# Delta-rule output gates: fp32 products inside the inverses, or fp32r products behind the HGRN queries

## The diff under test

The gate units leave the inverses. Their products are made after the HGRN queries with the three-product scheme of the other projections, and silu writes straight to the place where they are used. The DRAM store and reload go away. Loads are reordered so that the query weights come before the gate weights.

```diff
-    LOADS += [(_l, "gate", _i) for _i in range(2)] + [(_l, "hq", _i) for _i in range(2)] + [(_l, "hf", _i) for _i in range(4)]
+    LOADS += [(_l, "hq", _i) for _i in range(2)] + [(_l, "gate", _i) for _i in range(2)] + [(_l, "hf", _i) for _i in range(4)]
...
-                    if (what, i) == ("hf", 1):
...
-                        sp.dma_start(GT[:, :, lo_of(l):], gates_held[l][:, :, lo_of(l):]).then_inc(gates_back, 16)
...
-                def gate_products(u, k):
...
-                    if lo == 0:
-                        mm(ps[:, 7, CTX:2 * CTX], w, Hm[:, k, 0:CTX], start=(k == 0), stop=(k == KB - 1))
-                    last = mm(ps[:, 6, :], w, Hm[:, k, CTX:TOK], start=(k == 0), stop=(k == KB - 1))
...
-                gate_steps = [(u, k) for u in range(4) for k in range(KB)]
-                step_ends = [2, 4, 6, 8, 10] + [10 + 14 * p // 12 for p in range(1, 13)] + [27, 30, 32, 32]
...
-                        gate_work(4 * g + t)
...
-                        gate_work(4 * g + 2 + t)
...
                 gemm_parts(l, "hq", 1, [2, 3], p_high, p_low, lo)
                 for u in range(4):
+                    dst = free_pair(l, "gate", u)
+                    pe.wait_ge(gate_low_ready, 2 * l + u // 2 + 1)
+                    high, low = (z.rearrange("p (k n) -> p k n", k=KB) for z in (gate_part_high(u // 2), ring_r[:, slot(l, "gate", u // 2), :]))
+                    for k in range(KB):
+                        last = products(dst, high, low, k, slice(128 * (u % 2), 128 * (u % 2) + 128), p_high, p_low, lo)
+                    last.then_inc(gemm_out, 1)
+                for u in range(4):
                     sum_squares(l, "grms", u, 1, ones, lo)
...
-                for u in range(3):
-                    hold_gate(u)
...
-                    if t == 0:
-                        hold_gate(3)
...
+                def gate_high_part(i):
+
+                    n = LOADS.index((l, "gate", i))
+                    act.wait_ge(w_in_s[n % NSLOT], landed(n))
+                    af(gate_part_high(i), ring[:, n % NSLOT, :], ACT.Copy).then_inc(gate_high_ready, 1)
+                gate_high_part(0)
                 for u in range(4):
                     copied(l, "hq", u, af(HQ[:, u, lo:], tokens(finished(l, "hq", u), lo), ACT.Copy, scale=128 ** -0.5))
-                    if u % 2 == 1:
-                        proj_high_part(l, 9 + u // 2)
+                    if u == 1:
+                        gate_high_part(1)
+                proj_high_part(l, 9)
+                for u in range(4):
+                    copied(l, "gate", u, af(GT[:, u, lo:], tokens(finished(l, "gate", u), lo), ACT.Silu, bias=zero_col))
+                    if u == 1:
+                        proj_high_part(l, 10)
...
+                for i in range(2):
+                    dve.wait_ge(gate_high_ready, 2 * l + i + 1)
+                    at = slot(l, "gate", i)
+                    v.tensor_tensor(ring_r[:, at, :], ring[:, at, :], gate_part_high(i), ALU.subtract).then_inc(gate_low_ready, 1)
                 proj_low_part(l, 9)
                 proj_low_part(l, 10)
-                dve.wait_ge(gates_back, 16 * (l + 1))
+                dve.wait_ge(gemm_evac, number(UNITS, l, "gate", 3) + 1)
```

More of the change, by code:

```diff
@@ L59 @@
          + [("l2", i) for i in range(4)] + [("qkv", 10)] + [("l2", i) for i in range(4, 8)] + [("qkv", 11)]
-         + [("gate", i) for i in range(4)] + [("hq", i) for i in range(4)] + [("grms", i) for i in range(4)]
+         + [("hq", i) for i in range(4)] + [("gate", i) for i in range(4)] + [("grms", i) for i in range(4)]
          + [("hf", i) for i in range(8)] + [("hi", i) for i in range(NC)]
@@ L352, in trunk_program @@
         decays_kept = nc.dram_tensor("decays_kept", [DEPTH * 48 * 128], f32, kind="Internal").ap()
-        gates_held = nc.dram_tensor("gates_held", [DEPTH, 128, 4, TOK], f32, kind="Internal").ap()
-        gates_kept, gates_back = [sem(f"gates_kept{i}") for i in range(2)], sem("gates_back")
+        gate_high_ready, gate_low_ready = sem("gate_high_ready"), sem("gate_low_ready")
         k_done = sem("k_done")
@@ L480, in trunk_program, with gate_part_high @@
         GT = blocks(6)
-        def gate_stage(u):
-            return Sf[:, TOK * (u % 2):TOK * (u % 2 + 1)]
+        def gate_part_high(i):
+            return R_r[:, 4 if i == 0 else 2, 0:2048]
         def ada_held(p):
@@ L1016, in token_rows @@
                         pe.wait_ge(ada_read, 2 * l + 1)
-                        pe.wait_ge(gemm_evac, number(UNITS, l, "gate", 3) + 1)
                     if i >= 2:
@@ L1025, in _ @@
                 ada_finish(first + 2 * ADA_GDN[l] - 2, first)
-                def gate_products(u, k):
[L1029 to L1033, removed]
-                    if lo == 0:
-                        mm(ps[:, 7, CTX:2 * CTX], w, Hm[:, k, 0:CTX], start=(k == 0), stop=(k == KB - 1))
-                    last = mm(ps[:, 6, :], w, Hm[:, k, CTX:TOK], start=(k == 0), stop=(k == KB - 1))
-                    if k == KB - 1:
-                        last.then_inc(gemm_out, 1)
-                gate_steps = [(u, k) for u in range(4) for k in range(KB)]
-                step_ends = [2, 4, 6, 8, 10] + [10 + 14 * p // 12 for p in range(1, 13)] + [27, 30, 32, 32]
-                def gate_work(p):
-                    for u, k in gate_steps[step_ends[p]:step_ends[p + 1]]:
-                        gate_products(u, k)
                 pe.wait_ge(p1_done, base + NC)
-                for u, k in gate_steps[:step_ends[0]]:
-                    gate_products(u, k)
                 for g, size in enumerate(SIZES):
@@ L1829, in _ @@
                 act.wait_ge(rows_kept, 16 * (l + 1))
-                for kept_sem in gates_kept:
-                    act.wait_ge(kept_sem, 32 * (l + 1))
                 proj_high_part(l, 7)
```

## What the kernel has to compute

```python
zx = split_cols(hx @ w_in_l, IN_SIZES)      # q, k, v, GATE, b, a, ..., HGRN q, f, f, i, gate
zc = split_cols(hc @ w_in_l, IN_SIZES)
...
def readout(o, gate):                       # o: the delta rule's output, both directions summed
    y = rms_norm(o, norm_g) * jax.nn.silu(gate.reshape(b, l, GDN_HEADS, GDN_DV))
    return y.reshape(b, l, GDN_HEADS * GDN_DV)
```

```python
t_inv = triangular_solve(eye + lower, eye, left_side=True, lower=True, unit_diagonal=True)
```

## Where the time went without the edit

| what | value |
|---|---|
| time, median of 3 runs | 2374.14 us (2368.24 to 2375.33) |
| span of the profiled execution | 2368.1 us |
| busy TensorE / VectorE / ScalarE / GpSimd | 96% / 50% / 36% / 9% |
| layer 0, first gate step to first corner | 214.36 to 296.68 us |
| layer 1, first gate step to first corner | 1513.0 to 1592.0 us |
| GpSimd on queries and masks, layer 0 | 227.65 to 259.97 us, behind a DMA issued at 213.97 us |
| TensorE busy between 466 and 500 us, second half of the HGRN queries and after | 33.01 of 34 us |

### One profiled run, no edit

One profiled execution on the slowest core, in us unless ns is written; L12 is line 12 of the kernel. 1 busy time (PEld: TensorE's weight loads), 2 busy tenths in 40 slices (PEclk: granted clock), 3 DMA queues, 4 the chain that ended last, 5 costly groups with the idle time before them and its releaser, 6 DMA issues.

```text
span 2368.1 us, 43207 instructions
## 1 busy us (share of the span) xinstructions
PE 2273.0 (96%) x19352; PEld 1826.2 (77%) x19352; DVE 1184.7 (50%) x1864; ACT 860.0 (36%) x1242; POOL 219.4 (9%) x204
## 2 busy tenths in 40 slices
PE   7999899999999999999999899989999999999998
PEld 5876598876668788888888587559785579888886
DVE  4674353287463642424234577436348446443454
ACT  5362134225463422121223536232324455222333
POOL 3013410000210100000000101321000201000000
PEclk9999999989999999999999999999999999999999
DMA  8218101234301122121212222710212301332321
GB/s 316 63 57 271 58 23 43 70 105 130 116 1 42 40 80 67 59 71 54 72 54 72 89 63 71 256 53 27 64 55 69 118 19 54 107 107 89 102 94 54
DMA packets 161119, 198.44 MB, mean 84 GB/s; under 512 B 18294, under 2 KB 129368, under 8 KB 160295
## 3 DMA queue, kind: packets, MB, share of 16 engines
q1 hardware_dynamic: 155536, 186.25, 24.4%
q10 hardware_dynamic: 4695, 9.05, 1.1%
q0 software_dynamic: 704, 0.37, 0.2%
HBM read 184.60 MB, written 11.06 MB: 83 GB/s over the span
## 4 chain that ended last, share of the span: by engine, by line
PE 87%; DVE 6%; ACT 4%; issue 2%; DMA 0%; POOL 0%; DVEq 0%; ACTq 0%
PE ps L1488 35%; PE ps L819 16%; PE ps L1422 5%; PE ps L1036 3%; PE ps L912 2%; PE ps L1366 2%; PE ps L853 2%; PE ps L1461 2%; PE ps L1175 1%; PE ps L797 1%; PE ps L1193 1%; PE ps L806 1%; PE ps L1379 1%; PE ps L1396 1%; PE ps L997 1%
## 5 line engine op out<-in xcount | busy, mean ns | idle before, releaser
L1488 PE MATMUL ps<-region_r 128*128 128x512 f32 (+1 forms) x1536 | 376.3, 353 | 0.0
L1488 PEld LDWEIGHTS ps<-region_r 128*128 128x128 f32 x1536 | 270.6, 188 | 40.8
L1488 PE MATMUL ps<-region_r,weights_r 128*128 128x512 f32 (+1 forms) x768 | 229.5, 353 | 0.0
L2062 DVE TENSOR_TENSOR weights_r<-weights,region_r 128x2048 fp32r<-128x2048 f32 x62 | 141.9, 2288 | 119.8 <-ACT region_r L1604 119.7
L1488 PE MATMUL ps<-mixed_r,weights_r 128*128 128x512 f32 (+1 forms) x672 | 200.9, 353 | 0.0
L1488 PE MATMUL ps<-modulated_r,region_r 128*128 128x256 f32 (+1 forms) x624 | 186.6, 353 | 0.0
L1488 PE MATMUL ps<-mixed_r,region_r 128*128 128x256 f32 (+1 forms) x624 | 186.5, 353 | 0.0
L1488 PEld LDWEIGHTS ps<-region_r,weights_r 128*128 128x128 f32 x768 | 144.3, 188 | 20.5
L2002 ACT ACTIVATE region<-ps,cst 128x768 f32<-128x768 f32 (+1 forms) x64 | 50.2, 795 | 299.0 <-PE ps L1488 281.1
L2565 DVE TENSOR_TENSOR region_r<-region 128x768 fp32r<-128x768 f32 (+1 forms) x64 | 52.7, 824 | 198.2 <-ACT region L2002 198.2
L1488 PEld LDWEIGHTS ps<-mixed_r,weights_r 128*128 128x128 f32 x672 | 126.3, 188 | 18.1
(11 more groups left out here) (412 smaller groups left out, 4750.4 us busy)
## 6 DMA issues: line engine op xcount, KB each, us to landing
weights<-in_w_mlp SPq DMA_DIRECT2D x64, 1024.0 KB, 5.6
weights<-in_w_ada SPq DMA_DIRECT2D x40, 1024.0 KB, 5.2
weights<-in_w_in SPq DMA_DIRECT2D x34, 1024.0 KB, 5.2
region<-in_w_ada SPq DMA_DIRECT2D x8, 1024.0 KB, 17.1
weights<-in_w_out SPq DMA_DIRECT2D x8, 1024.0 KB, 6.6
x_kept<-residual SPq DMA_DIRECT2D x2, 3072.0 KB, 12.8
region<-decays_kept ACTq DMA_DIRECT2D x4, 1536.0 KB, 11.6
residual<-x_kept SPq DMA_DIRECT2D x2, 3072.0 KB, 10.2
```

The source lines that it names most:

```text
L1488: last = mm(dst[:, CTX + a:CTX + b], w[:, k, m], r[:, a:b], start=(k == 0 and r is r_low), stop=(k == KB - 1 and w is low))
L2062: v.tensor_tensor(ring_r[:, at, :], ring[:, at, :], mlp_high(j), ALU.subtract).then_inc(w_low_ready, 1)
```

## Expected

The prediction took TensorE to set the pace of the inverses: 65 us given back against 55.5 us added, -9.5 us, with 3 to 4 us put back for the clock, gives 2368 us, range 2354 to 2386.

## Measured

The kernel now needs 1.5% more time.

The change makes the kernel slower: 2409.12 us (2406.72 to 2413.62) against 2374.73 us for the kernel before (medians of four runs each), a ratio of 1.0147 with a 95% interval of 1.0131 to 1.0164. The profiled execution's span went from 2368.1 to 2404.9 us, 36.8 us more.

The account below looks back on a forecast made before the run.

Parts of the forecast that it names:

- The new products: Behind the HGRN queries: 32 steps of three products, 34 us in layer 0, 21 to 22 in layer 1, 55.5 added.
- An fp32 gate step: In the inverses before the change: 1.28 us in layer 0, two thirds in layer 1; 41 and 27 us, 68 in all.
- the time given back: From taking the gates out of the inverses: 32 us in layer 0 and 33 in layer 1, 65 in all.
- 6 to 8 us of waits between engines: In each layer's inverses without filler: new waits over five levels, a level about 5 us against 3.8 us of products.
- instruction gaps of 1 to 3 us: In the inverses: no longer absorbed once the filler is gone; counted with the clock at 3 to 4 us.
- One term: Layer 1's inverses: 33 us taken off, beside 27 us of gates and 6 to 8 us of new waits.
- More of the inverses at the low clock level: Inverses and first corners without filler: more at the low level; 3 to 4 us put back, instruction gaps included.
- The rival that the prediction named: Inverses: small products alone don't hold the clock, 20 phases take 1.5 not 1.0 us, only 48 us return, 2382 us.
- GpSimd's copies of the diagonals: Layer 0: 3.5 us of copies follow queries and masks ending near 260 us; corners not before about 264, against 296.7.
- The stage of layer 1: Inverses of layer 1 before the change: read as lasting 79.0 us, against 82.3 for layer 0.

## Afterwards

### Why the prediction was wrong

The prediction was 2368 us, 6 us faster than the kernel before; the kernel took 2409.12 us, 1.47% slower than 2374.73. The main cause: TensorE runs the inverses at the pace of its instruction stream, about 3.5 us for each block of 256 instructions. The gate products there had mostly filled time in which it would have stood idle between such blocks. Taking them out, 68 us by the prediction's count, gave back only 19.8 us (15.4 in layer 0 and 4.4 in layer 1), while the fp32r products behind the HGRN queries cost 53.0 us.

In what follows a stage is the inverses of one layer, up to the first corner product (the first of the 64x64 products behind them). A phase is one round of small products in it, 96 matmul records, and a level is four phases. "issue" is idle time for which the profile names no engine.

- The new products were to cost 55.5 us, at 0.355 us a product over 768 tokens, with the conversions of the weights hidden. That was right: 32.6 and 20.4 us. With only a quarter of these products the kernel took 2376.83 us, level with the kernel before.
- An fp32 gate step was to cost 1.28 us in layer 0 and two thirds of it in layer 1, 68 us for all. The trace of the kernel before bears the size out, if a little low: where steps follow each other they start 1.29 us apart (278.17 and 279.46 us), and one alone between two phases takes 1.49. What failed is the next step.
- The step that failed is the time given back. The prediction put a level without gates at about 5 us, from 3.8 us of products and a little waiting for the other engines, and took 65 us off the two stages. A level of the kernel after takes 10.6 to 10.9 us (the second to fourth begin at 229.62, 240.26 and 250.90 us, the fifth at 261.81). TensorE runs 128 matmul records, mostly stands idle for 1.5 to 1.8 us with nothing in the trace to release it, and runs the next 128; these levels have 384 records and so three blocks of 3.5 us. In the kernel before the same three levels took 11.0, 15.3 and 11.8 us with four or five gate steps in each. The gates were not free in all places, but 41 us of them made the stage of layer 0 only 14.6 us longer, and 27 us made that of layer 1 3.8 us longer.
- The prediction replaced the gates by 6 to 8 us of waits between engines in each layer. Those are small: VectorE held TensorE up for 3.7 us in layer 0. Idle time with no releaser, "issue", was 28.2 us there and 31.1 us in layer 1, against 6.4 and 8.1 us in the kernel before. The prediction saw instruction gaps of 1 to 3 us and put them, together with the clock, at 3 to 4 us. They were the pace of the stage: 2021 records are 15.8 blocks, and at 3.5 us 55 of 65.5 us.
- One term did not follow from the prediction's own numbers. It took 33 us off layer 1, where it counted 27 us of gates and 6 to 8 us of new waits, which leaves 19 to 21. With that the sum would have been 51 to 53 us given back against 55.5 added, a kernel 2.5 to 4.5 us slower before anything for the clock. The measured 4.4 us are far below this too, so the main error is the one above.
- More of the inverses at the low clock level was right, and more than foreseen, a mean grant of 0.51 and 0.50 against 0.96 and 0.94. It was not the cause. With one fp32 filler product behind each phase the grant rose to 0.85 and 0.87, and the stages stayed at 65.6 and 64.9 us, the time at 2407.0 us. The rival that the prediction named, phases of 1.5 us on a low clock and 2382 us, had the right side and the right length of a phase's products (94 records in 1.48 us), but the wrong mechanism and too small a size.
- GpSimd's copies of the diagonals, for which the corner products wait, were taken as the bound for the corners of layer 0, about 264 us. The bound is real but was not reached: the corners started at 279.1 us. With half the small products left out they started at 264.8 us, released by GpSimd.
- A slip in reading hid a hint. The stage of layer 1 was taken to end at 1592.0 us, the start of the last of the second corner products, where the first corner product starts at 1582.1. So layer 1, with 27 us of gates, took 69.1 us and not 79.0, against 80.1 for layer 0 with 41. The kernel after takes 65.5 and 65.3: without gates the two layers are equally long, and the gates of layer 1 had cost almost nothing.

That blocks of instructions are what binds rests on changing their number. 2560 more small records a layer, with nothing waiting for them, added 40 packets on the instruction queue and 146.3 us, 3.66 us a block, where their own work is 77 us at most. With half the small products left out, the time fell by 32.5 us, and in layer 1 the stage took 39.1 us at a clock of 0.56. What sets the 3.5 us of a block is open. Data traffic does not, in the quiet part: with the 2560 added records a layer blocks came every 3.69 us while data moved at 5 GB/s. At the start of each stage blocks took longer (starts at 213.58, 219.15 and 225.90 us) while weight loads kept the DMA busy (mean share 0.91 at 321 GB/s between 1530 and 1545 us, at the same place of layer 1); that the loads cause it was not isolated.

### What to carry to other kernels

Where a stage consists of very many tiny matmuls, count instructions before counting work: look for idle times put down to "issue" that return after a fixed count (here 128 matmuls with their weight loads) and don't fall on the program's phases. Work of few, long instructions placed in such a stage is free as long as it fits into the idle time: 18 us of filler in each stage cost nothing here, while 41 us of gates cost 15. Moving such work to a stage where TensorE never waits pays its full price, even at a cheaper rate. To shorten such a stage, make fewer instructions; here a faster clock changed nothing.

### What the runs showed of the hardware that was not expected

A block of 256 TensorE instructions costs 3.4 to 4.0 us when they are this small and data traffic is low, and 5.6 and 6.8 us for the first two blocks of layer 0, beside weight loads. The idle part shrinks as the work in the block grows, from 1.5 to 1.8 us with 1.93 us of work to 0.99 us where a filler product stands in it. Queue 8 carries one packet of 16 KB for each block: 153 in the kernels before and after, 193 with 10240 more instructions.

In the kernel after, TensorE ran the inverses at a mean grant of 0.51 and 0.50 while busy for about half of each stage, and with 2560 more small records a layer at 0.50 over 120 us, busy for 53%. In the kernel before the same products with gates between them ran at 0.96 and 0.94.
